# Eight attention items of a decoder block computed between the weight units of its input projection

### Which function is being tuned?

```python
h = _modulate(_rms_norm(x, norm1_g[l]), shift1, scale1)
proj = h @ w_in[l]
fq, fk, fv, fz, nq, kc, vc, ksl, vsl, kw, vw, gz = jnp.split(proj, split_at, axis=-1)
fq = _rms_norm(_heads(fq, FOX_HEADS), fox_q_norm[l])
fk = _rms_norm(_heads(fk, FOX_HEADS), fox_k_norm[l])
log_f = jax.nn.log_sigmoid(fz + b_forget[l])
o_fox = _fox_attention(fq, fk, _heads(fv, FOX_HEADS), log_f)   # s = q k / sqrt(128) + cum_q - cum_k; softmax; p v
...
k_cmp = _rms_norm(_compress(_heads(kc, NSA_KV_HEADS), cmp_pe_k[l], cmp_w1_k[l], cmp_w2_k[l]), cmp_k_norm[l])
v_cmp = _compress(_heads(vc, NSA_KV_HEADS), cmp_pe_v[l], cmp_w1_v[l], cmp_w2_v[l])
...
mix = jnp.concatenate([o_fox, o_nsa], axis=-1) @ w_out[l]
x = x + gate1[:, None, :] * mix
h = _modulate(_rms_norm(x, norm2_g[l]), shift2, scale2)
x = x + gate2[:, None, :] * (jnp.square(jax.nn.relu(h @ w_up[l])) @ w_down[l])
```

### Which lines change?

The second half of the projections' own order is cut in two, so that the fox queries (`OWN[0:2]`) are complete when the blocks of the NSA keys begin (`FOX_FROM`). From there on one fox item goes on every three units: scores one unit on, maximum and exponential at the second, normalisation and transposes at the third, copy at the fourth, values at the fifth. All use single tiles (`p`, `pT`) and the banks `mb[0]` to `mb[2]`, and the results wait in `fkT`. The attention keeps the sixteen NSA items, in the order group, branch, head; it begins with three steps of four compression units each and no item. `GROW` moves to the ninth compression unit, and the seven slots of `fv` and of three quarters of `fkT` are free from there without a guard. Four of the six window sums of GpSimd move to VectorE. Semaphores are merged to make room for the new ones. The diff, cut to its core:

```diff
@@ -73,10 +73,11 @@
 
     out = [(b, u) for b in range(B_Q) for u in range(EARLY[b])]
     out += [(0, u) for u in units_of(0)] + [Z] + [(1, u) for u in units_of(1)]
-    rest = [(b, u) for b in range(B_FV, B_Q) for u in units_of(b)]
-    own = [(b, u) for b in OWN for u in range(8)]
-    for i, unit in enumerate(rest):
-        out += [unit] + own[i * len(own) // len(rest):(i + 1) * len(own) // len(rest)]
+    for blocks, mine in (((B_FV, B_FV + 1), OWN[0:2]), ((B_SLC, B_WIN, B_CMP), OWN[2:4])):
+        rest = [(b, u) for b in blocks for u in units_of(b)]
+        own = [(b, u) for b in mine for u in range(8)]
+        for i, unit in enumerate(rest):
+            out += [unit] + own[i * len(own) // len(rest):(i + 1) * len(own) // len(rest)]
     return out
@@ -89,6 +90,7 @@
 UNIT = {unit: n for n, unit in enumerate(ORDER)}
 SECOND = UNIT[0, EARLY[0]]
 UNIT_Z = UNIT[Z]
+FOX_FROM = UNIT[B_SLC, EARLY[B_SLC]]
@@ -166,13 +168,18 @@
 START_SLOT = R + len(EXTRA)
 ACT_SLOTS = range(START_SLOT + 1, START_SLOT + 9)
 START_END = PLACE["w", UNIT_Z - 2] + 1
-GROW = PLACE["w", UNIT_OUT]
@@ -180,12 +187,14 @@
         if i < R + 1 + len(ACT_SLOTS):
             active = (*active, *ACT_SLOTS)
         if i == GROW:
-            last.update({k: i - 1000 for k in KCV_SLOTS})
-            for rank, slots_of in enumerate((Q_SLOTS, FK_SLOTS, FV_SLOTS, KRAW_SLOTS)):
+            last.update({k: i - 1000 + k for k in (*FK_SLOTS[1:], *FV_SLOTS)})
+            last.update({k: i - 500 for k in KCV_SLOTS})
+            for rank, slots_of in enumerate((Q_SLOTS, FK_SLOTS[0:1], KRAW_SLOTS)):
                 last.update({k: i - 1 + 0.1 * rank + 0.01 * (k - slots_of[0]) + 0.05 for k in slots_of})
@@ -436,18 +446,11 @@
     return (s.w_hi[:, n % HL].rearrange("p (k n) -> p k n", k=2), s.w_lo[:, n % HL].rearrange("p (k n) -> p k n", k=2))
 
 
-def own_bank(s, b):
-
-    return s.mb[3 if b in (FQ_FIRST, B_Q) else 0]
-
-
 def await_start(pe, s, b, u, m):
 
     if b >= B_Q:
-        if b == FQ_FIRST + 1:
-            pe.wait_ge(s.key_read, 8)
-        elif b >= B_Q and b != FQ_FIRST:
-            pe.wait_ge(s.q_copied, 1 + b - B_Q)
+        if b != FQ_FIRST:
+            pe.wait_ge(s.q_copied, OWN.index(b))
@@ -646,6 +660,27 @@
                 act.wait_ge(turned, t + 1)
                 nc.scalar.activation(s.fkT[:, t, :], s.mb[t % 2][:, :], ACT.Copy,
 scale=s.cols[:, 1, V_FOX_K:V_FOX_K + 1]).then_inc(s.key_read, 1)
+
+            def read_queries(t):
+                act.wait_ge(fq_turned, t + 1)
+                nc.scalar.activation(fqT[:, 4 * t:4 * t + 4, :].rearrange("p h t -> p (h t)"), s.mb[2][:, :], ACT.Copy,
+                                     scale=s.fq_gain[:, :]).then_inc(fq_read, 1)
+
+            def fox_exp(i):
+                act.wait_ge(max_ready, i + 1)
+                if i:
+                    act.wait_ge(pt_done, i)
+                nc.scalar.activation(p, s.mb[1][:, :], ACT.Exp, bias=nmax, accum_out=rsum).then_inc(p_ready, 1)
+
+            def fox_copy(i):
+                act.wait_ge(pt_done, i + 1)
+                if i:
+                    act.wait_ge(pv_done, i)
+                nc.scalar.activation(pT, s.mb[2][:, :], ACT.Copy).then_inc(pt_ready, 1)
+
+            def keep_out(t):
+                act.wait_ge(pv_done, 4 * t + 4)
+                nc.scalar.activation(s.fkT[:, t, :], s.mb[0][:, :], ACT.Copy).then_inc(out_kept, 1)
@@ -696,6 +731,14 @@
                     if ended(n, back) == b:
                         read_key(t)
                         read_key(t + 1)
+                if at(n, 2) is not None:
+                    fox_exp(at(n, 2))
+                if at(n, 4) is not None:
+                    fox_copy(at(n, 4))
+                if n - FOX_FROM in (1, 9):
+                    read_queries((1, 9).index(n - FOX_FROM))
+                if n - FOX_FROM in (16, 28):
@@ -723,6 +766,51 @@
                 for m in range(TM):
                     mm = nc.tensor.transpose(s.mb[t % 2][:, m * P:(m + 1) * P], kst[:, m, (t % 4) * HD:(t % 4 + 1) * HD], s.ident)
                 mm.then_inc(turned, 1)
+
+            def turn_queries(t):
+                pe.wait_ge(fq_normed, 4 * t + 4)
+                if t:
+                    pe.wait_ge(pt_ready, 2)
+                for h in range(4):
+                    mm = nc.tensor.transpose(s.mb[2][:, h * P:(h + 1) * P], s.qraw[:, (NSA + 4 * t + h) * HD:(NSA + 4 * t + h + 1) * HD],
+                                             s.ident)
+                mm.then_inc(fq_turned, 1)
+
+            def fox_scores(i):
+                if i == 0:
+                    pe.wait_ge(scaled, 4)
+                    pe.wait_ge(s.gates_ready, 1)
+                    pe.wait_ge(s.key_read, 8)
+                    pe.wait_ge(aux_set, 1)
+                else:
+                    pe.wait_ge(p_ready, i)
+                bank = s.mb[1]
+                nc.tensor.matmul(bank[:, :], s.ident_bf[:, :], s.mask_bf[:, :], start=True, stop=False, skip_group_check=True)
+                pe.wait_ge(aux_ready, i + 1)
+                nc.tensor.matmul(bank[:, :], aux[:, i % 2, :], s.auxR[:, :], start=False, stop=False, skip_group_check=True)
+                pe.wait_ge(fq_read, i // 4 + 1)
+                nc.tensor.matmul(bank[:, :], fqT[:, i, :], s.fkT[:, i, :], start=False, stop=True,
+                                 skip_group_check=True).then_inc(s_done, 1)
+
+            def fox_turn(i):
+                pe.wait_ge(pn_ready, i + 1)
+                if i:
+                    pe.wait_ge(pt_ready, i)
+                if i == 2:
+                    pe.wait_ge(fq_read, 2)
+                for b in range(TM):
+                    mm = nc.tensor.transpose(s.mb[2][:, b * P:(b + 1) * P], p[:, b * P:(b + 1) * P], s.ident)
+                mm.then_inc(pt_done, 1)
+
+            def fox_values(i):
+                pe.wait_ge(pt_ready, i + 1)
+                if i == 4:
+                    pe.wait_ge(out_kept, 1)
+                for b in range(TM):
+                    mm = nc.tensor.matmul(s.mb[0][:, (i % 4) * P:(i % 4 + 1) * P], s.fv[:, b, i * HD:(i + 1) * HD],
+                                          pT[:, b * P:(b + 1) * P], start=i % 4 == 0 and b == 0, stop=b == TM - 1,
+                                          skip_group_check=True)
+                mm.then_inc(pv_done, 1)
 
             def project_narrow():
 
@@ -762,6 +850,14 @@
                     if n > SECOND and ended(n, back) == b:
                         turn_key(t)
                         turn_key(t + 1)
+                if n - FOX_FROM in (-1, 7):
+                    turn_queries((-1, 7).index(n - FOX_FROM))
+                if at(n, 3) is not None:
...
@@ -837,11 +933,31 @@
...
                     else:
                         row = {B_SLC: 1, B_WIN: 2}.get(b, 0)
                         nc.vector.scalar_tensor_tensor(out=v, in0=v, scalar=r, in1=s.gain_bc[:, row, :], op0=ALU.mult,
                                                        op1=ALU.mult).then_inc(normed, 1)
+
+            def fox_aux(i):
+                if i >= 2:
+                    dve.wait_ge(s_done, i - 1)
+                nc.vector.tensor_scalar(aux[:, i % 2, :], s.decay[:, 0:P], s.base[0:ND, C_M1 + i:C_M1 + i + 1],
+                                        s.base[0:ND, C_M2 + i:C_M2 + i + 1], ALU.mult, ALU.add).then_inc(aux_ready, 1)
+
+            def fox_maximum(i):
+                dve.wait_ge(s_done, i + 1)
+                if i:
+                    dve.wait_ge(p_ready, i)
+                nc.vector.tensor_reduce(nmax, s.mb[1][:, :], AX.X, ALU.max, negate=True).then_inc(max_ready, 1)
+
+            def fox_normalise(i):
+                dve.wait_ge(p_ready, i + 1)
+                nc.vector.tensor_scalar(rinv[:, 0:1], rsum, 1e-30, None, ALU.max).then_inc(r_ready, 1)
+                dve.wait_ge(r_ready, 2 * i + 1)
+                nc.vector.reciprocal(rinv[:, 1:2], rinv[:, 0:1]).then_inc(r_ready, 1)
@@ -905,6 +1021,8 @@
                 for i in range(first, last):
                     stream(i, i + 1)
                     if i == first:
+                        if at(n, 3) is not None:
+                            fox_normalise(at(n, 3))
@@ -923,6 +1041,10 @@
                 if closing is not None:
                     for m in range(min(last - first, 3), 3):
                         evacuate(closing, m)
+                if at(n, -1) is not None:
+                    fox_aux(at(n, -1))
+                if at(n, 2) is not None:
+                    fox_maximum(at(n, 2))
                 if n == 5:
                     dve.wait_ge(gains_in, 48)
                     nc.vector.tensor_scalar(s.gain_bc[:, 0, :], s.gain_bc[:, 0, :], SCALE, None, ALU.mult).then_inc(scaled, 1)
...
@@ -980,36 +1102,35 @@
...
+        ITEMS = 2 * NSA
+        FIRST = 3
+
+        TASKS = [("nq", 0), ("nq", 1), ("rotated", 0), ("keys", 0), ("hidden", 0), ("layer2", 0), ("keys", 2), ("hidden", 1),
```

(121 more changed lines are left out.)

161 lines of the change are left out of this document (85 added, 76 removed).

### What does the profiler show before the change?

The page is one execution under the profiler, slowest core; times in us unless marked ns, Lnnn a source line. Parts: engine busy times, 40 slices in busy tenths (PEclk is TensorE's granted clock), DMA queues, the critical chain, the costliest instruction groups (busy, mean ns, idle before and its releaser), DMA issues. The chain is left out here.

```text
span 953.7 us, 10777 instructions; the slowest of 8 cores (944.3 to 953.7 us)
## 1 busy us (share of the span) xinstructions
PE 871.4 (91%) x3806; PEld 680.5 (71%) x3816; DVE 787.6 (83%) x1053; ACT 513.3 (54%) x754; POOL 121.0 (13%) x79
## 2 busy tenths in 40 slices
PE   5888999999899999999787868899999999999997
PEld 3666788888687777778576646667677777777775
DVE  6978888888879787988888575788888888889887
ACT  5233322143443333433554656677777777777774
POOL 0000000000000000000693146210111111110000
PEclk9778788999899999999898889999999999999999
DMA  8989999999899999998355464897899999999995
GB/s 265 328 239 337 308 321 289 303 330 306 255 311 311 333 328 320 325 317 306 111 166 182 177 242 158 263 315 256 271 325 335 320 334 323 321 335 322 334 325 202
DMA packets 75174, 272.96 MB, mean 286 GB/s; under 512 B 8390, under 2 KB 9033, under 8 KB 74608
## 3 DMA queue, kind: packets, MB, share of 16 engines
q1 hardware_dynamic: 75024, 272.15, 87.8%
q0 software_dynamic: 96, 0.12, 0.0%
HBM read 271.59 MB, written 0.52 MB: 285 GB/s over the span
## 5 line engine op out<-in xcount | busy, mean ns | idle before, releaser
L333 ACT ACTIVATE w_hi<-w_raw 128x1024 fp32r<-128x1024 f32 x175 | 184.1, 1059 | 218.3 <-DMA w_raw<-in_weights 168.7
L339 DVE TENSOR_TENSOR w_lo<-w_raw,w_hi 128x1024 fp32r<-128x1024 f32 x175 | 225.0, 1298 | 71.3 <-ACT w_hi L333 68.9
L339 DVE TENSOR_TENSOR w_lo<-keys_values,w_hi 128x1024 fp32r<-128x1024 f32 x150 | 191.8, 1294 | 27.5 <-ACT w_hi L333 24.2
L333 ACT ACTIVATE w_hi<-keys_values 128x1024 fp32r<-128x1024 f32 x150 | 158.8, 1061 | 48.6 <-PE product_bank L431 48.4
L429 PE MATMUL product_bank<-w_hi,act_hi 128*128 128x512 f32 x384 | 159.8, 416 | 22.3 <-DVE w_lo L339 11.0
L349 DVE CUSTOM_DVE_ANT_0 w_raw<-w_raw,c_spread 128x1024 f32<-128x1024 f32 x145 | 172.9, 1218 | 6.0 <-DMA w_raw<-in_ada 5.8
L430 PE MATMUL product_bank<-w_lo,act_hi 128*128 128x512 f32 x384 | 157.4, 410 | 0.0
L431 PE MATMUL product_bank<-w_hi,act_lo 128*128 128x512 f32 x384 | 157.3, 410 | 0.0
L429 PE MATMUL product_bank<-w_hi,o_hi 128*128 128x512 f32 x320 | 134.0, 419 | 10.5 <-DVE w_lo L339 5.1
L431 PE MATMUL product_bank<-w_hi,o_lo 128*128 128x512 f32 x320 | 125.5, 392 | 0.0
L430 PE MATMUL product_bank<-w_lo,o_hi 128*128 128x512 f32 x320 | 125.3, 392 | 0.0
(11 more groups left out here) (255 smaller groups left out, 1197.1 us busy)
## 6 DMA issues: line engine op xcount, KB each, us to landing
w_raw<-in_weights SPq DMA_DIRECT2D x175, 512.0 KB, 7.7
keys_values<-in_weights SPq DMA_DIRECT2D x150, 512.0 KB, 11.0
w_raw<-in_ada SPq DMA_DIRECT2D x149, 512.0 KB, 7.3
keys_values<-in_ada SPq DMA_DIRECT2D x12, 512.0 KB, 6.5
front_work<-in_ada SPq DMA_DIRECT2D x9, 512.0 KB, 9.2
keys_values<-in_x SPq DMA_DIRECT2D x3, 1024.0 KB, 11.0
act_slots<-in_ada SPq DMA_DIRECT2D x6, 512.0 KB, 20.3
front_work<-in_x SPq DMA_DIRECT2D x1, 1024.0 KB, 16.4
```

Of the source, the lines that this page charges most:

```text
L333: nc.scalar.activation(s.w_hi[:, n % HL], s.slots[SLOT[i]], ACT.Copy).then_inc(s.w_hi_ready, 1)
L339: nc.vector.tensor_tensor(s.w_lo[:, n % HL], s.slots[SLOT[i]], s.w_hi[:, n % HL].bitcast(F32), ALU.subtract).then_inc(s.w_lo_ready, 1)
```

### How long did it take before?

| | us |
|---|---|
| time, median of 3 runs | 950.92 |
| the profiled execution's own time | 955.55 |
| its span on the slowest core | 953.7 |
| spans of the eight cores | 944.3 to 953.7 |

### Faster or slower?

The edit cost 2.2% of the run time.

The changed kernel takes 976.71 us (median of 4 runs, 969.45 to 987.51) against 950.82 us (948.04 to 973.39, 4 runs). The ratio is 1.0221, with a 95% interval of 1.0177 to 1.0266. The kernel is slower, and the time lies outside the forecast range of 933 to 956 us; whether it is slower by more than 2% the interval leaves open. The profiled execution took 969.45 us, with spans of 953.1 to 967.6 us.

What follows compares the result with a forecast made beforehand. It took TensorE and DMA as both nearly full in the projections, and neither in the attention, where work goes in turns. Projections +18 us and attention -23 us gave -5 us, near 946 us; expected 945 us, between 933 and 956.

Steps and rivals of the forecast that it cites:

- 18 - 23 = -5 us: Projections grow by about 18 us, attention shrinks by about 23 us, and the difference passes through to the kernel's time.
- TensorE's share of the items, 22 us: In the projections: 8 x 2.6 = 21 us of scores, transposes and values, plus 1 us for the queries' transposes.
- 4 us of idle time to fill: In the projections, of about 100 us: idle TensorE time takes up 4 us of the moved work, leaving about 18 us growth.
- the steps on the other engines lie a unit behind: In the projections: the items' dependent steps lie a unit behind, so they should rarely wait; no time counted.
- the 3.0 us for which an item keeps VectorE in the attention: In the attention: 3.0 us per item including its wait for the exponential; eight, with auxiliary rows made earlier, remove 24 us.
- the four window sums that move to VectorE put about 4 us back: In the attention: four window sums moving from GpSimd to VectorE add about 4 us.
- the later items hide some 3 us of weight splits: In the attention: the later items cover some 3 us of the remaining weight splits.
- the sum had +1: In the attention, beside the 24 us removed: about 4 us back for window sums, some 3 us of weight splits hidden.
- let the difference pass through the later stages unchanged: Behind the attention: DMA at 0.9 or more and prefetched slots full in either kernel, so -5 us passes through.
- The early slots: Weight slots freed earlier: said to matter only for how soon they fill; no time counted.
- Its strongest way to a slower kernel: In the projections: items' steps make TensorE wait, VectorE being busy too; growth 30 us, about 958 us; no separate chance given.

### Why was the prediction wrong?

The main cause of the slower time: the eight fox items cost more in the projections than they had cost in the attention. With the items left out of the changed kernel, the stretch from near 330 us to the end of the projections took 122.6 us, against 145.6 us with them (on another chip; 147.0 and 147.1 us in two variants with all items on the same chip): they cost 23 to 24.5 us there. With the items left out of the kernel before, its attention shrank from 139.4 to 126.9 us: they had cost 12.5 us there. The prediction had counted 18 us and 24 us. In ratios to the kernel before: 1.0221 with the items in the projections, 0.9898 for the same kernel without them, and 0.9901 for the kernel before without them. So the items are worth 1.0% in the old place and some 3.3% in the new one (1.0221 / 0.9898, from different chips; 2.8% by a variant on the same chip, 1.0175, whose only difference is that the extra weight slots open late).

The forecast was 18 - 23 = -5 us; measured, in the mean of the cores' spans, were +21.0 - 7.7 - 0.8 = +12.5 us. Of the 17.5 us between them 15.3 lie in the attention.

Point by point:

- The prediction put TensorE's share of the items, 22 us, into a stretch with 4 us of idle time to fill, so that the projections would grow by 18 us. TensorE's busy time did grow by 22.0 us (111.5 to 133.5), and the stretch by 25.0 us (120.6 to 145.6); the end of the projections moved by 21.0 us. With TensorE's part of the items alone the stretch was 13.0 us longer than without items, for 19.2 us of work, as that part took up more idle time than was counted (10.8 us fell to 4.5 us). The new order of the units and the single bank of the own queries, which the prediction put at nothing, cost 2.1 us.
- It had the steps on the other engines lie a unit behind, so that TensorE should rarely wait for them. This step failed. With maximum, exponential, normalisation and copy beside it, the stretch takes 10.0 us more than with TensorE's part alone: TensorE waits 6.2 us for normalised probabilities ahead of the transposes and 1.1 us more at the boundary to the attention, and is busy for 2.4 us more, which is not explained. VectorE and ScalarE take 12 and 22 us more there (114.1 against 102.1, 68.5 against 46.4 us busy).
- It took the 3.0 us for which an item keeps VectorE in the attention as what the item costs, so that eight and their auxiliary rows were worth 24 us. This failed step is the one that turned the sign. An item's 3.0 us include 0.84 us of waiting, and the stretch has a second chain beside it: GpSimd's window sums, then ScalarE's and VectorE's halves of them, then the compression units. With the items left out of the kernel before, ScalarE waited 12.5 us for GpSimd's sums (0.3 us with the items there) and TensorE 13.5 us for split weights (5.5 us); 12.5 us of the 24 us were gained. Only the absence of the items showed this chain.
- It let the four window sums that move to VectorE put about 4 us back. With the sums back on GpSimd the attention was 7.3 us shorter. A pair of them takes 1.96 us while GpSimd is idle but 3.93 us while it rotates keys, and it stands in the chain at the head of two of the three steps that have no items.
- Not in the prediction: ScalarE's scalings of the late `w_ada` pieces now end in the last of the attention's steps, where they had ended two steps before the last, and GpSimd's three last sums behind them held up the end by 4.18 us instead of 0.32. With the scalings earlier the wait fell to between 0.32 and 1.04 us, and the attention shrank by 3.6 us.
- It also let the later items hide some 3 us of weight splits, which no run measured by itself. All that the change does to the attention beside taking out the items' 12.5 us comes to +4.8 us, where the sum had +1. The window sums and the late end alone are 7.3 and 3.6 us, so the rest of the new order gave back about 6 us (an estimate, if these add).
- It let the difference pass through the later stages unchanged, as the DMA is at 0.9 or more to the end and the prefetched slots are full when the attention ends. That the difference passes is right: the rest takes 357.6 us before and 356.9 us after. The reason is not shown: the page before has the DMA at 0.7 and 0.8 in three of the five slices behind the attention, and around the end of the attention, from 600 to 620 us, the changed kernel's DMA still moved 342 GB/s. The early slots were worth nothing: with them undone the attention took 131.5 instead of 131.7 us.
- Its strongest way to a slower kernel had VectorE's load make TensorE wait in the projections, which grow by 30 us, for 958 us. TensorE's waits for VectorE did come, with a growth of 21 to 25 us; what made the time worse than 958 us was the small gain in the attention, which this case had not combined with it.

One thing stays open. The mean spans of the cores in the two profiles differ by 12.5 us, the times by about 20 us. Some 4.0 us of the gap can be put down to the changed kernel's profile, which reached the stretch near 330 us that much earlier (328.1 against 332.1 us; its variants reached it between 328.7 and 334.6 us). On another chip, where the spans of every run are known, the variant whose extra weight slots open late and the kernel before differ by 16.6 us in the mean span (967.5 against 950.9), so the two profiles seem to understate the difference. The profiled execution of the kernel before took 955.55 us, the others that the ratio uses 948 to 951 us; where those 5 us lay can't be read, as the others have no trace.

### What carries over to other kernels?

Before work is moved out of a stage, look at what else must pass there and how much of it the work now covers: price the removal by the second chain (here the window sums, split weights and rotations, which left 12.5 us of 24), not by the durations of what is removed. Before it is moved into a stage, check all engines of that stage: here TensorE's own part of the work cost 13.0 us beside a nearly full TensorE, and its steps on other engines, though a unit behind, 10.0 us more. Leaving the work out of the old kernel and out of the new one, two small edits, prices both places directly.

### What did the runs show of the hardware?

VectorE's operations with two operands in SBUF slow down beside GpSimd's. A split of 128x1024 takes 1.22 us with GpSimd idle (at 516.65 in the kernel before) and 1.9 us in the changed attention while GpSimd rotates (five in 9.54 us). GpSimd's own operations stretch too: the same 128x512 product took 1.28 us at 484.65, mostly with VectorE idle, and 2.15 us at 490.51 beside the splits. The Trainium skill's page "SBUF — State Buffer", in its section "SBUF: two separate sides", says that a VectorE instruction with two inputs in SBUF and a GpSimd instruction that reads SBUF share a port pair, which the first to start holds for its whole instruction. The rows here agree with that: the pair of window sums went from 1.96 to 3.93 us, twice its length, when GpSimd was busy.

The granted clock of TensorE was 0.73 on average in the changed attention's first part, a mixture of its levels of 1.2 and 2.4 GHz, where TensorE was busy for 29.93 of 52.25 us with idle stretches of up to 7.8 us; before, it was 0.91 where it was busy for 58.06 of 72.54 us. In the projections with TensorE's part alone it was 1.00.
